# Hybrid decoder layer: every transpose by VectorE in blocks of 32x32 instead of TensorE, attend behind gate 14

## What was changed

The identity matrix, its load and all TensorE transposes go. VectorE transposes in blocks of 32x32: 20 instructions on 32 partitions for the values (10 ahead of the read of u0, 10 behind it), 20 for the extra tokens' probabilities, and 16 of 16 blocks each (512 elements a partition) for the main probabilities, the last 12 of these behind the read of the pooling mix. The copies out of PSUM that followed the old transposes go too. The product of the main probabilities with the values moves from behind gate 10 to behind gate 14. GpSimd clears two small tiles at the start, so that blocks are whole.

```diff
-            pe.wait_ge(ident_in, 16)
-            pe.wait_ge(ms_done, 1)
-            pe.wait_ge(ks_done, 1)
-            pe.transpose(PS[:, AUX, 0:P], vT[:, HP:HP + WIN], ident[:, :])
-            pe.transpose(PS[:, AUX, P:2 * P], vT[:, HP + WIN:KEYS], ident[:, :])
-            pe.transpose(PS[0:SMALL, AUX, 2 * P:3 * P], vs[:, :], ident[:, :]).then_inc(vtok_full, 1)
             project_u(0)
...
-            def turn_xprob():
...
-            def turn_prob():
...
             def attend_x():
-                pe.wait_ge(xturned, 1)
+                pe.wait_ge(xmasked, 1)
+                pe.wait_ge(vtok_done, QUADS * QUADS + QUADS)
+                pe.wait_ge(xturned, QUADS * QUADS + QUADS)
...
             def attend():
-                pe.wait_ge(turned, 2 * NKV)
+                pe.wait_ge(turned, QUADS * QUADS)
...
-            between = {6: turn_xprob, 7: turn_prob, 9: attend_x, 10: attend}
+            between = {9: attend_x, 14: attend}
...
-            dve.wait_ge(vtok_full, 1)
-            dve.tensor_copy(vtok[:, 0:2, :], twice(AUX, P))
-            dve.tensor_copy(vtok[0:SMALL, 2, :], PS[0:SMALL, AUX, 2 * P:3 * P]).then_inc(vtok_done, 1)
+
+            def quad(i):
+                return slice(i * QUAD, (i + 1) * QUAD)
+
+            def turn_rows(quads, out, columns, rest, done):
+
+                blocks = columns.rearrange("p (t n) -> p t n", t=2)
+                for i in quads:
+                    for j in range(QUADS):
+                        dve.transpose(out[quad(j), 0:2, quad(i)], blocks[quad(i), :, quad(j)]).then_inc(done, 1)
+                    dve.transpose(out[0:QUAD, 2, quad(i)], rest[quad(i), :]).then_inc(done, 1)
+
+            dve.wait_ge(ks_done, 1)
+            turn_rows((0, 1), vtok, vT[:, HP:KEYS], vs[:, :], vtok_done)
             read_u(0)
+            turn_rows((2, 3), vtok, vT[:, HP:KEYS], vs[:, :], vtok_done)
...
+            def turn_prob(i):
+
+                blocks = prob[:, :, :, :].rearrange("p v c (t n) -> p (v c t) n", t=2)
+                turned_blocks = probT[:, :, :, :].rearrange("p v c (t n) -> p (v c t) n", t=2)
+                for j in range(QUADS):
+                    dve.transpose(turned_blocks[quad(j), :, quad(i)], blocks[quad(i), :, quad(j)]).then_inc(turned, 1)
...
-            dve.wait_ge(xturn_full, 1)
-            dve.tensor_copy(xprobT[:, 0:2, :], twice(AUX, P))
-            dve.tensor_copy(xprobT[0:SMALL, 2, :], PS[0:SMALL, AUX, 2 * P:3 * P]).then_inc(xturned, 1)
-            for v in range(NKV):
-                for kt in range(2):
-                    dve.wait_ge(turn_full, 2 * v + kt + 1)
-                    dve.tensor_copy(probT[:, v, kt, :], PS[:, SCORES + 2 * v + kt, :]).then_inc(turned, 1)
+            dve.wait_ge(xprob_done, 1)
+            turn_rows(range(QUADS), xprobT, xprob[:, 0:2 * WIN], xprob[:, 2 * WIN:2 * WIN + QUAD], xturned)
+            dve.wait_ge(prob_done, NKV)
+            turn_prob(0)
             for n in range(2):
                 dve.wait_ge(mix_full, n + 1)
...
                 ins.then_inc(free["dve"], 1)
+            for i in range(1, QUADS):
+                turn_prob(i)
```

More of the change, by code:

```diff
@@ L43 @@
 NEAR = slice(HP, HP + WIN)
+QUAD = 32
+QUADS = P // QUAD
 SMALL = DEC_T + HP
@@ L159, in hybrid_layer @@
         vec = tile("vec", [N_VEC])
-        ident, ones = tile("ident", [P]), tile("ones", [P])
+        ones = tile("ones", [P])
         qT, kT, vT = tile("qT", [NQ, OWN]), tile("kT", [KEYS + DEC_T]), tile("vT", [KEYS + DEC_T])
@@ L179, in hybrid_layer @@
         early, end = overlay(early_at, [
-            ("sqx", [KD, COLS]), ("prob", [NKV, NQ, 2 * WIN]), ("probT", [NKV, 2, NQ * WIN]), ("vtok", [3, P]),
-            ("xprob", [XKEYS]), ("xprobT", [3, P]), ("qx", [P]), ("ks", [SMALL]), ("vs", [SMALL]),
+            ("sqx", [KD, COLS]), ("prob", [NKV, NQ, 2 * WIN]), ("probT", [NKV, NQ, 2 * WIN]), ("vtok", [3, P]),
+            ("xprob", [2 * WIN + QUAD]), ("xprobT", [3, P]), ("qx", [P]), ("ks", [SMALL]), ("vs", [QUAD]),
             ("sum2", [NG, U_EXT]), ("sum4", [NG, U_EXT]), ("table", [N_TABLE]),
@@ L198, in hybrid_layer @@
         w_in = [sem(f"w_in{n}") for n in range(RING)]
-        vec_in, ident_in, table_in = sem("vec_in"), sem("ident_in"), sem("table_in")
+        vec_in, table_in = sem("vec_in"), sem("table_in")
         cache_in, pool_in, conv_in = sem("cache_in"), sem("pool_in"), sem("conv_in")
@@ L203, in hybrid_layer @@
         units_done, mix_full, down_full = sem("units_done"), sem("mix_full"), sem("down_full")
-        ssq_full, vtok_full, xscores_full, scores_full = (sem("ssq_full"), sem("vtok_full"), sem("xscores_full"),
-                                                          sem("scores_full"))
-        xturn_full, turn_full, xo_full, o_full = sem("xturn_full"), sem("turn_full"), sem("xo_full"), sem("o_full")
+        ssq_full, xscores_full, scores_full = sem("ssq_full"), sem("xscores_full"), sem("scores_full")
+        xo_full, o_full = sem("xo_full"), sem("o_full")
         y_added = sem("y_added")
@@ L248, in acc @@
             return PS[:, banks(name)[n], :]
-        def twice(bank, n):
-            return PS[:, bank, 0:2 * n].rearrange("p (a n) -> p a n", a=2)
         def scores_of(v):
@@ L278, in _ @@
                 if i == 2:
-                    sp.dma_start(ident[:, :], tables[:, T_IDENT:T_MASK]).then_inc(ident_in, 16)
                     sp.dma_start(table[:, T_MASK:N_TABLE], tables[:, T_MASK:N_TABLE]).then_inc(table_in, 16)
@@ L381, in _ @@
             project_u(1)
+            pe.wait_ge(ms_done, 1)
+            pe.wait_ge(ks_done, 1)
             pe.wait_ge(qx_done, 1)
-            pe.wait_ge(vtok_done, 1)
             pe.wait_ge(cache_in, 32)
@@ L390, in _ @@
             project_u(3)
-            def turn_xprob():
[L393 to L398, removed]
-            def turn_prob():
-                pe.wait_ge(prob_done, NKV)
-                for v in range(NKV):
-                    for kt in range(2):
[L404 to L407, removed]
             def mix_pool(n):
@@ L431, in attend @@
                         rows = slice(v * HD, (v + 1) * HD)
-                        ins = pe.matmul(PS[rows, SCORES + 2 * v, :], vtok[:, kt, rows], probT[:, v, kt, :],
+                        ins = pe.matmul(PS[rows, SCORES + 2 * v, :], vtok[:, kt, rows], probT[:, v, :, kt * WIN:(kt + 1) * WIN],
                                         start=kt == 0, stop=kt == 1)
                 ins.then_inc(o_full, 1)
-            between = {6: turn_xprob, 7: turn_prob, 9: attend_x, 10: attend}
+            between = {9: attend_x, 14: attend}
             for n in range(2 * KD):
@@ L512, in _ @@
             a.wait_ge(xmax_done, 1)
-            a.activation(xprob[:, :], xprob[:, :], ACT.Exp, bias=xstat[:, 1:2], accum_out=xstat[:, 2:3])
+            a.activation(xprob[:, 0:XKEYS], xprob[:, 0:XKEYS], ACT.Exp, bias=xstat[:, 1:2], accum_out=xstat[:, 2:3])
             a.activation(xstat[:, 3:4], xstat[:, 3:4], ACT.Exp).then_inc(xexp_done, 1)
@@ L655, in _ @@
             dve.wait_ge(xscores_full, 1)
-            dve.scalar_tensor_tensor(xprob[:, :], PS[:, AUX, 0:XKEYS], SCALE, xmask, ALU.mult, ALU.add).then_inc(xmasked, 1)
+            dve.scalar_tensor_tensor(xprob[:, 0:XKEYS], PS[:, AUX, 0:XKEYS], SCALE, xmask, ALU.mult, ALU.add).then_inc(xmasked, 1)
             dve.wait_ge(xmasked, 1)
-            link(dve.tensor_reduce(xstat[:, 0:1], xprob[:, :], AX.X, ALU.max))
+            link(dve.tensor_reduce(xstat[:, 0:1], xprob[:, 0:XKEYS], AX.X, ALU.max))
             link(dve.tensor_tensor(xstat[:, 0:1], xstat[:, 0:1], sinkx, ALU.max))
@@ L670, in _ @@
             link(dve.reciprocal(xstat[:, 4:5], xstat[:, 2:3]))
-            dve.tensor_scalar(xprob[:, :], xprob[:, :], xstat[:, 4:5], None, ALU.mult).then_inc(xprob_done, 1)
+            dve.tensor_scalar(xprob[:, 0:XKEYS], xprob[:, 0:XKEYS], xstat[:, 4:5], None, ALU.mult).then_inc(xprob_done, 1)
+            def turn_prob(i):
[3 more added lines that the diff above has]
+                    dve.transpose(turned_blocks[quad(j), :, quad(i)], blocks[quad(i), :, quad(j)]).then_inc(turned, 1)
             for v in range(NKV):
@@ L776, in _ @@
             link(pool.memset(qx[:, :], 0.0))
+            link(pool.memset(xprob[:, XKEYS:2 * WIN + QUAD], 0.0))
+            link(pool.memset(vs[:, :], 0.0))
             wait_read(pool, "v")
```

## The computation

```python
h = rmsnorm(x, g_mix)
u, q, k, v, gl = jnp.split(h @ w_in, splits, axis=-1)
a = pool_mix(u, pool_prefix, pos0, w_pool_grp, pool_scale)
o, k_state, v_state = attend(q, k, v, sinks)     # below
ga, gb = jnp.split(jax.nn.sigmoid(gl), 2, axis=-1)
mixed = ga * (a @ w_branch_pool) + gb * (o @ w_branch_attn)
x = x + mixed @ w_out
f, conv_state = conv_ffn(x, conv_prefix, g_ffn, w_up, conv_w, conv_b, w_down)
x = x + f

# attend, prompt: a block of 128 queries sees its own and the previous 128 keys
s = jnp.einsum('bnqkgd,bnskd->bnkgqs', qb, kk) * ATTN_SCALE
p = sink_softmax(s, mask, sinks)                 # the sink is one more logit
o = jnp.einsum('bnkgqs,bnskd->bnqkgd', p, vv)
# attend, sample: 8 new tokens see 128 cached keys and themselves
```

## Where the time went without the edit

| | before |
|---|---|
| median of 3 runs | 240.53 us (238.56 to 240.95) |
| profiled execution, time | 240.13 us |
| its span (core 6) | 238.3 us |
| TensorE matmul busy | 224.4 us, 94% |
| VectorE busy | 88.4 us, 37% |
| ScalarE busy | 56.0 us, 23% |
| GpSimd busy | 30.8 us, 13% |
| chain that ended last | TensorE 84%, DMA 6%, VectorE 3%, ScalarE 3% |

### One profiled run, no edit

How to read it: one execution, slowest core, us unless ns; L and a number is a source line. 1 busy time by engine, 2 the same in 40 slices (tenths; PEclk the granted TensorE clock), 3 DMA queues, 4 the chain that set the end, 5 groups by cost and what they waited for, 6 DMA issues and landing times.

```text
span 238.3 us, 4400 instructions; the slowest of 8 cores (235.5 to 238.3 us)
## 1 busy us (share of the span) xinstructions
PE 224.4 (94%) x1818; PEld 218.7 (92%) x1818; DVE 88.4 (37%) x304; ACT 56.0 (23%) x136; POOL 30.8 (13%) x74
## 2 busy tenths in 40 slices
PE   6667999999999999999999999999999999999990
PEld 5556989999979999999999999999999999999980
DVE  1420639905120343112464554646556461000013
ACT  3230203710001000223542332424233251000010
POOL 0000540781000000442000000000000022111110
PEclk9799999999999999999999999999999999999996
DMA  6999999999999999999999999988988870000002
GB/s 128 245 307 322 311 269 299 331 321 308 332 337 318 326 337 345 330 340 330 329 329 340 322 340 298 297 285 272 309 250 285 269 268 0 3 0 3 0 0 95
DMA packets 10675, 60.34 MB, mean 253 GB/s; under 512 B 1504, under 2 KB 2416, under 8 KB 3872
## 3 DMA queue, kind: packets, MB, share of 16 engines
q1 hardware_dynamic: 10080, 58.92, 77.6%
q0 software_dynamic: 288, 0.84, 0.9%
q10 hardware_dynamic: 288, 0.31, 0.4%
HBM read 58.66 MB, written 1.40 MB: 252 GB/s over the span
## 4 chain that ended last, share of the span: by engine, by line
PE 84%; DMA 6%; DVE 3%; ACT 3%; SPq 2%; issue 0%; DVEq 0%
PE PS L329 63%; PE PS L482 17%; DMA ring<-weights 6%; ACT prob L520 2%; SPq L270 1%; PE PS L378 1%; PE PS L432 1%; PE PS L405 1%; SPq L269 1%; ACT L526 1%; DVE big L647 0%; DVE prob L640 0%; DVE yg L768 0%; PE PS L417 0%; PE PS L490 0%
## 5 line engine op out<-in xcount | busy, mean ns | idle before, releaser
L329 PE MATMUL PS<-h2g,ring 128*128 128x138 f32 x704 | 83.4, 280 | 0.0
L329 PEld LDWEIGHTS PS<-h2g,ring 128*128 128x128 f32 x704 | 83.2, 189 | 0.0
L482 PE MATMUL PS<-act,ring 128*128 128x136 f32 x352 | 40.9, 279 | 0.0
L482 PEld LDWEIGHTS PS<-act,ring 128*128 128x128 f32 x352 | 40.8, 190 | 0.0
L543 ACT ACTIVATE conv<-ext,vec 128x138 f32<-128x138 f32 x44 | 19.7, 495 | 52.1 <-DVE ext L725 52.1
L329 PEld LDWEIGHTS PS<-hn,ring 128*128 128x128 f32 x256 | 30.6, 189 | 1.3 <-issue 0.8
L329 PE MATMUL PS<-hn,ring 128*128 128x138 f32 x256 | 31.5, 281 | 0.2 <-ACT gates L526 0.2
L737 DVE SCALAR_TENSOR_TENSOR conv<-ext,vec,conv 128x138 f32<-128x138 f32 x88 | 27.8, 358 | 0.8
L329 PE MATMUL PS<-xg,ring 128*128 128x138 f32 (+1 forms) x128 | 17.0, 288 | 1.6 <-DMA ring<-weights 1.6
L724 DVE TENSOR_TENSOR ext<-PS,inv 128x138 f32<-128x138 f32 x22 | 6.6, 302 | 32.0 <-PE PS L329 32.0
L329 PEld LDWEIGHTS PS<-xg,ring 128*128 128x128 f32 x128 | 16.2, 189 | 2.5 <-DMA ring<-weights 2.1
(11 more groups left out here) (136 smaller groups left out, 177.7 us busy)
## 6 DMA issues: line engine op xcount, KB each, us to landing
ring<-weights SPq DMA_DIRECT2D x53, 1024.0 KB, 17.8
xT<-x SPq DMA_DIRECT2D x4, 266.0 KB, 7.1
ring<-weights SPq DMA_DIRECT2D x4, 256.0 KB, 7.8
u<-uext POOLq DMA_DIRECT2D x1, 336.0 KB, 8.5
table<-tables SPq DMA_DIRECT2D x1, 297.0 KB, 15.8
wgrp<-pool_w SPq DMA_DIRECT2D x1, 256.0 KB, 18.2
y<-yg SPq DMA_DIRECT2D x1, 192.0 KB, 1.9
y<-yg ACTq DMA_DIRECT2D x1, 192.0 KB, 2.2
```

The costliest lines, as they stand in the source:

```text
L329: ins = pe.matmul(out, w, row(n), start=n == 0, stop=n == count - 1)
L482: ins = pe.matmul(acc(f"down{m}")[:, 0:TOKENS], w, act[:, k, :], start=k == 0, stop=k == NFF - 1)
```

## Timing with the edit

New time over old: 0.9929, so faster.

| | before | after |
|---|---|---|
| median | 241.06 us (22 runs) | 239.01 us (22 runs) |
| ratio | | 0.9929 (0.9902 to 0.9956) |
| profiled execution, time | 240.13 us | 239.92 us |
| its slowest core, span | core 6, 238.3 us | core 0, 238.1 us |
| TensorE matmul busy | 224.4 us | 222.4 us |

By the ratio the change is worth 0.71% of 241.06, 1.7 us (1.1 to 2.4): faster, and less than 1%.

A forecast was written before the change was run, and what follows sets the result against it. TensorE was taken to bound the changed stage: transposes of 0.33, 1.74 and 0.33 us leave its queue, 240.53 - 2.40 = 238.13 us, while VectorE's new work should cause no wait. Predicted 238.2 us, range 237.1 to 240.6.

The forecast's parts named there:

- TensorE bounds the stage: Changed stage: from about 24 us TensorE runs without a gap through projections, scores and gates; work removed comes off the end.
- the 22 transposes held its queue for 2.40 us: TensorE's queue: 0.33 us for the extra tokens' probabilities, 1.74 for the main ones, 0.33 for the values.
- The twenty small value transposes: VectorE, ahead of the score mask, where it also waits for TensorE: about 0.15 us each, 3 us, should about fit.
- three small reads in 0.44 us: VectorE rows of the kernel before, from which each small transpose was priced at about 0.15 us.
- The large transposes: VectorE: 16 of 512 elements, about 0.62 us each from four copies in 2.48 us; the last twelve end at 65.
- the 68.6 of the forecast: Earliest start of attend on TensorE: 55.4 plus seven gates of 1.89 us; so it does not wait.
- Attend's output hides under gate 15: VectorE behind attend: two copies of 512, about 1.3 us, hidden under gate 15's 1.89, with little to spare.
- The feared case: Large transposes 1.55 us each, ending near 79: attend waits some 7 us, gate 9 about 2; about 246 us; slower 0.17.

## Review

### Why the prediction was right, and where its prices failed

- **TensorE bounds the stage, and the 22 transposes held its queue for 2.40 us: right, and the main cause of the gain.** Without them the stretch from the sum-of-squares matmul to the first branch matmul fell from 54.32 to 52.63 us, and the median of the kernel from 241.06 to 239.01 us (ratio 0.9929, 0.9902 to 0.9956). With all 22 made on TensorE again, unread, beside VectorE's, the stretch was 54.72 us and the kernel as slow as before (ratio 1.0023, 0.9973 to 1.0074). So the gain is queue time of the limiting engine, not the saved copies or hand-offs.
- **The twenty small value transposes take 3 us and fit ahead of the score mask: wrong, and the reason for 1.7 us instead of 2.4.** The price of 0.15 us was taken from three small reads in 0.44 us. A transpose of 64 elements took 0.24 us by itself and the next started 0.26 us later: twenty took 5.2 us. The room was not read off at all: before, VectorE waited 1.48 us for the projection u0 and 1.56 us for the scores, and the two copies that went took 0.6 us, so 3 us would have fitted (an estimate from these rows) and 5.2 us did not. The scores were ready at 30.3 us on core 2 and the mask began at 32.29; a further wait of 0.98 us behind the mask took up part of the delay, and maximum, exponentials and ScalarE's read of gate 0 came 0.39 us later than before, while TensorE came to gate 3 0.33 us earlier; so TensorE's wait for the PSUM bank that gate 3 takes over from gate 0 grew from 0.16 to 0.89 us. 2.40 - 0.73 = 1.67 us, against 1.69 measured in the stretch. With ten of the twenty moved behind VectorE's read of the last projection u3 and nothing removed, the wait was 0.16 us again and the stretch 51.90 us: the missing 0.73 us came back. With the values alone back on TensorE the stretch was 52.23 us, so moving the values as it was done cost 0.4 us by itself.
- **Why that price failed.** The three reads, of 15, 8 and 130 elements, overlap: by their own durations (0.17, 0.16 and 0.28 us) they would take 0.61 us and they took 0.44. The transposes do not: four with durations of 0.24 us took 1.03 us, more than their sum. The Trainium skill, page "VectorE: DVE Perf Modes", section "Two Vector instructions with no wait between them", states that an instruction waits for all earlier ones when its input or output starts in another group of 32 partitions than the last; nearly every transpose here changes one, and the trace agrees with it (0.26 us from start to start). No run changed the partitions alone.
- **The large transposes cost 0.62 us and end near 65, ahead of attend: right in kind, a little short in price.** They took 0.73 us each (2.90 us for four); the last ended at 68.51 on core 0, whose stretch began 1.75 us later than that of the core that the forecast read. Attend, the product of the main probabilities with the values, started there at 73.16, later than the 68.6 of the forecast would give: its sum had seven gates behind the pooling mix, but neither the mix nor the extra tokens' products, 0.95 us each. So 4.65 us were to spare. With attend behind gate 10 a wait of 2.9 us was there, behind gate 12 it was not.
- **Attend's output hides under gate 15: right.** The first branch matmul follows gate 15 without a wait (70.75 to 72.74 on core 2).
- **The feared case, a transpose at 2.5 times a copy:** a large one took 0.73 us against 0.62, 1.2 times. The sum of that case was loose as well: at 1.55 us each the last would have ended near 77 (47.9 + 3 + 6.2 + 1.2 + 18.6), not 79.
- **The total.** 238.2 us was forecast and 239.01 measured, within the range of 237.1 to 240.6. The range would have held any gain up to 3.4 us, so lying in it says little by itself; the size is told by the stretch, 1.69 us of the 2.40 forecast. The median before also lay 0.5 us higher in the larger sample than in the three runs that the forecast started from.

### What to carry to other kernels

Work that leaves the engine that bounds a stage is worth at most its time in that engine's queue, read from start to start. Price what another engine takes over by rows of the same kind and of the same pattern of overlap, not by the mean of a pipelined group, and put it where nothing behind it on that engine feeds the bounding one: here the same twenty transposes cost 0.73 us ahead of the score mask and nothing when half of them stood behind it. Before moving a consumer later, look for the place where its wait reaches zero: behind gate 10 the wait cost 2.96 us of the stretch, behind gate 12 nothing.

### What the runs showed of the hardware that was not expected

A wait of 2.9 us was followed by a long spell at a lower clock, and the kernel took 1.117 times the time of the kernel before. With attend behind gate 10, TensorE ran at a granted clock of 1.00 (2.4 GHz) on six cores and waited 2.9 us. On three of them it went on near the level of 1.2 GHz for a few microseconds (0.50 on core 1 between 64 and 66 us) and came back to 1.00; on the other three it stayed at 1.00. Between about 72 and 76 us all six fell to 0.81, and stayed there until about 235 us with no wait in between. Eight records of a branch unit, 1.11 us otherwise, then took 1.30. In every one of six timings six to eight cores had a mean granted clock of 0.86 to 0.88, and the time was 267.4 to 269.7 us; the course of the clock is known for one of them.

That the wait brings this about on so many cores is the likeliest reading, but it is not shown. With attend behind gate 12, without the wait, the clock was 1.00 from 64 to 230 us on all eight cores in the one execution whose course is known; in four others two or four cores had a mean of 0.87 to 0.88. Against it stand three things. With attend behind gate 10, cores 2 and 3 of the same execution as the six were at 0.81 from about 16 us on and rose again near 175 us, although their wait came only at 68. The kernel before, which has no such wait, had two or four cores at a mean clock of 0.81 to 0.88 in 8 of the 19 timings taken beside it. And in the kernel after core 0 waited 3.5 us for its first weights, went on at 0.50, came back to 1.00 at 23 us, and no fall followed.
A VectorE transpose on 32 partitions has a high price of starting: 32 elements took 0.20 us, 64 took 0.236, 512 took 0.703, so about 1 ns an element ((703 - 236) / 448) on top of some 0.17 us, an estimate from these three.
